# Last stage's projections as two halves of 264 columns, the samples' vectors by way of DRAM, and a planner that charges changes of tiling

**Profile.** How to read it: one execution, slowest core, us unless ns; L and a number is a source line. 1 busy time by engine, 2 the same in 40 slices (tenths; PEclk the granted TensorE clock), 3 DMA queues, 4 the chain that set the end, 5 groups by cost and what they waited for, 6 DMA issues and landing times.

```text
span 1768.7 us, 60653 instructions; the slowest of 8 cores (1760.3 to 1768.7 us)
## 1 busy us (share of the span) xinstructions
PE 1660.0 (94%) x23125; PEld 954.9 (54%) x23125; DVE 1142.4 (65%) x2364; ACT 1030.5 (58%) x1887; POOL 168.1 (10%) x213
## 2 busy tenths in 40 slices
PE   7898999899989999999999999999899999999998
PEld 3544555455555555555555555545456666666443
DVE  4665886677765888888989797988843222222443
ACT  4679888888876766767676766767531111111222
POOL 2000000000000001111111111110311111100000
PEclk9899999899999999999999999999999999999999
DMA  9732223022202021404040404040356565543442
GB/s 244 104 62 74 39 39 85 30 39 39 37 16 50 15 50 26 74 15 85 13 87 3 86 15 85 15 85 15 62 96 109 102 98 99 102 78 62 150 154 111
DMA packets 65857, 121.48 MB, mean 69 GB/s; under 512 B 39973, under 2 KB 40206, under 8 KB 62302
## 3 DMA queue, kind: packets, MB, share of 16 engines
q0 software_dynamic: 24512, 72.91, 25.0%
q1 hardware_dynamic: 41070, 44.70, 8.4%
HBM read 177.10 MB, written 13.47 MB: 108 GB/s over the span
## 4 chain that ended last, share of the span: by engine, by line
PE 74%; DVE 11%; issue 8%; ACT 5%; DMA 1%; DVEq 0%; ACTq 0%; SPq 0%
PE pb L1020 23%; PE pb L1236 12%; PE pb L1246 6%; PE pb L1277 6%; PE pb L949 4%; PE pb L1104 3%; PE pb L1123 3%; PE pb L1084 2%; PE pb L1110 1%; DVE s_ARENA L1802 1%; PE pb L1064 1%; PE pb L983 1%; PE pb L969 1%; PE pb L1172 1%; PE pb L1105 1%
## 5 line engine op out<-in xcount | busy, mean ns | idle before, releaser
L1020 PE MATMUL pb<-s_hTB,s_WB 128*128 128x512 bf16 x1536 | 394.8, 386 | 0.1
L1236 PE MATMUL pb<-s_hTB,s_WB 128*128 128x347 bf16 (+1 forms) x1440 | 214.8, 311 | 1.0 <-ACTq L1295 1.0
L1942 DVE TENSOR_TENSOR s_ARENA<-pb,s_ARENA 128x347 f32<-128x347 f32 (+1 forms) x96 | 49.8, 519 | 246.4 <-PE pb L1246 245.0
L1541 ACT ACTIVATE s_ARENA<-pb 128x347 f32<-128x347 f32 (+1 forms) x90 | 41.4, 461 | 283.8 <-PE pb L1236 283.8
L1020 PE MATMUL pb<-s_HA,s_WB 128*128 128x512 bf16 x768 | 197.8, 386 | 0.2 <-DVE s_shc L1676 0.2
L1020 PEld LDWEIGHTS pb<-s_hTB,s_WB 128*128 128x128 bf16 x1536 | 126.2, 99 | 126.2 <-issue 7.3
L1236 PEld LDWEIGHTS pb<-s_hTB,s_WB 128*128 128x128 bf16 x1440 | 140.7, 98 | 71.9 <-issue 1.4
L1415 ACT CAST s_ARENA<-pb 128x512 bf16<-128x512 f32 x192 | 109.9, 584 | 94.6 <-PE pb L1105 94.3
L747 POOL DMA_DIRECT2D s_WB<-w_in x106 | 57.1, 539 | 1028.9 <-PE pb L1020 424.9
L1246 PE MATMUL pb<-s_HA,s_ARENA 128*128 128x347 bf16 (+1 forms) x768 | 115.7, 311 | 0.0
L1422 ACT CAST s_ARENA<-pb 128x512 bf16<-128x512 f32 x160 | 93.7, 586 | 34.7 <-PE pb L1123 34.3
(11 more groups left out here) (268 smaller groups left out, 3388.5 us busy)
## 6 DMA issues: line engine op xcount, KB each, us to landing
s_WB<-w_in POOLq DMA_DIRECT2D x106, 512.0 KB, 6.0
s_hTB<-xprev SPq DMA_DIRECT2D x8, 1024.0 KB, 13.1
s_ARENA<-xown SPq DMA_DIRECT2D x8, 1024.0 KB, 5.2
s_hTB<-xown SPq DMA_DIRECT2D x8, 1024.0 KB, 5.3
yp<-s_hTB SPq DMA_DIRECT2D x16, 512.0 KB, 2.7
s_ARENA<-wout POOLq DMA_DIRECT2D x11, 512.0 KB, 7.3
s_ARENA<-swkv SPq DMA_DIRECT2D x8, 512.0 KB, 4.9
o_wkvs<-s_ARENA SPq DMA_DIRECT2D x8, 512.0 KB, 4.0
```

Source lines behind the costliest of these rows:

```text
L1020: i = pe.matmul(ps(key)[:, 0:PT], lhsT=wt[:, kc, :], rhs=HT[p // 2][:, kc, cols(p)], start=(kc == 0), stop=(kc == 15))
L1236: i = pe.matmul(ps(st, h)[:, 0:c.stop - c.start], lhsT=wt[:, kc, :], rhs=hTB[:, kc, c], start=(kc == 0), stop=(kc == 15))
```

**Timings so far.**

| what | value |
|---|---|
| median of 3 runs | 1771.46 us (1768.93 to 1822.88) |
| profiled execution, its own time | 1769.79 us |
| span of its slowest core | 1768.7 us (cores: 1760.3 to 1768.7) |
| TensorE matmul busy | 1660.0 us, 94% |
| TensorE weight load busy | 954.9 us, 54% |
| VectorE busy | 1142.4 us, 65% |
| ScalarE busy | 1030.5 us, 58% |
| GpSimd busy | 168.1 us, 10% |
| chain that ended last | PE 74%, DVE 11%, issue 8%, ACT 5%, DMA 1% |

**Computes.**

```python
h = rmsnorm(x, norm_g)
z = h @ w_in                                   # 2048 -> 10368 columns
z_sh, z_rg, z_lx, z_lg, z_m = split(z)
zs = z_sh + rwkv_mu * (z_prev - z_sh)          # token shift; samples: state_shift
r, k, v, zw, za = split(zs)
decay, a = f(zw), sigmoid(w_iclr0 + za @ w_iclr_up)
# RWKV-7, per token and head, S is 64 x 64:
S = S * d_t + (S a_t) b_t^T + v_t k_t^T ;  y_t = S r_t
o_r = (groupnorm(y) + bonus) * silu(z_rg)
# RG-LRU: causal convolution of z_lx, gates, linear scan
o_g = hseq * silu(z_lg)
merged = sigmoid(m_r) * (o_r @ w_out_rwkv) + sigmoid(m_g) * (o_g @ w_out_lru)
out = rmsnorm(x + merged @ w_out)
```

**Modification.** Three things. In stage 3 a weight tile meets the 528 columns (512 of tokens, 16 of samples) in two matmuls of 264, each half in its own bank, and what reads the banks reads halves. A sample vector set (6 x 16 rows of 128) is transposed once for each pair of heads, stored to DRAM as rows, and each of the five spread vectors is loaded from there by two DMAs that broadcast over 64 partitions, into two SBUF buffers; GpSimd's step and the matmuls with ones are gone. The planner charges TensorE for changes between whole, half and quarter tilings of the array, ranks steps by it, has new costs for many steps, and all of `LANES` is new; SyncE follows the plan's own order.

```diff
-AHEAD = 1.04
+AHEAD = 1.0369
 WARM = 0.5
+STAY, TURN = 0.0756, 0.11
+WHOLE = {"x", "xt", "xts", "st", "z24", "z", "lz", "rg", "lg", "me", "kks", "bos", "pm", "pv", "sb", "sr"}
+
+def tiling(st):
+    return "w" if st[0] in WHOLE else "l" if st[0] == "lora" else "q"
...
                 rank = x.place + SWITCH * (x.table is not None and x.table != loaded)
+                if e == "P":
+                    rank += STAY * (tiling(x.step) != shape)
...
+            if e == "P" and tiling(st) != shape:
+                us, shape = us + TURN, tiling(st)
...
         if samp:
+            pe(of("sr"), 0.25, "A", 0.3, (of("b2"), "A"), (("sr", 3, hp - 1), "S"), (("xts", 3), "D"))
+            op(of("sr"), "S", 2.5, (of("sr"), "A"))
             for i in range(5):
                 st = of("sb", i)
-                op(st, "G", 2, (of("b2"), "A") if i == 0 else (of("sb", i - 1), "P"), (("sb", 3, hp - 1, 4), "P"), (("xts", 3), "D"))
-                op(st, "P", 0.53, (st, "G"), banks=[("p", 2, 1, [(st, "D")])])
-                op(st, "D", (2.59, 1.36, 2.8, 3.0, 2.6)[i], (st, "P"), (of("sb", i - 1), "D"), (("sy", 3, hp - 1), "S"))
+                op(st, "S", 2.5, (of("sr"), "S"), (of("sb", i - 2), "D") if i > 1 else (("sb", 3, hp - 1, 3 + i), "D"),
+                   (("xts", 3), "D"))
+                op(st, "D", (2.35, 1.15, 2.35, 2.35, 2.35)[i], (st, "S"), (of("sb", i - 1), "D"), (("sy", 3, hp - 1), "S"))
...
+    HALF = NCOL // 2
+
+    def halves(p):
+        return [slice(0, HALF), slice(HALF, NCOL)] if SAMP[p] else [slice(0, PT)]
...
-        for st in plan.steps:
+        for st in plan.order["S"]:
...
+            elif k == "sr":
+                hp = st[2]
...
+                sp.wait_ge(*emptied(st))
+                sp.dma_start(out=rows_d[hp % 2].rearrange("h r k -> r h k"),
+                             in_=VROW[0:96, :].rearrange("q (h k) -> q h k", k=64)).then_inc(s("rows"), 16)
+            elif k == "sb":
+                hp, i5 = st[2:]
+                if i5 == 0:
...
+                    sp.wait_ge(s("rows"), 16 * (hp + 1))
+                q = 5 * hp + i5
+                if q > 1:
+                    sp.wait_ge(s("bc"), q - 1)
+                v0 = (0, 5, 1, 2, 3)[i5] * NS
+                for h2 in range(2):
+                    sp.dma_start(out=BCAST[q % 2][h2 * 64:(h2 + 1) * 64, :, :],
+                                 in_=rows_d[hp % 2, h2, v0:v0 + NS, :].partition_broadcast(64)).then_inc(
+                                     s("ld_bc%d" % (q % 2)), 16)
...
                 for kc in range(4 * q, 4 * q + 4):
-                    i = pe.matmul(ps(key)[:, 0:PT], lhsT=wt[:, kc, :], rhs=HT[p // 2][:, kc, cols(p)], start=(kc == 0),
-                                  stop=(kc == 15))
-                if q == 3:
-                    i.then_inc(fill(key), 1)
-                    if SAMP[p]:
-                        samples(key, 1, wt, hTB)
+                    for m, c in enumerate(halves(p)):
+                        i = pe.matmul(ps(key, m)[:, 0:c.stop - c.start], lhsT=wt[:, kc, :],
+                                      rhs=HT[p // 2][:, kc, first + c.start:first + c.stop], start=(kc == 0), stop=(kc == 15))
+                        if kc == 15:
+                            i.then_inc(fill(key, m), 1)
...
-            elif k == "sb":
-                hp, i5 = st[2:]
-                pe.wait_ge(s("dg"), 5 * hp + i5 + 1)
-                for hf in range(2):
-                    pe.wait_ge(*room(st, hf))
-                    pe.matmul(ps(st, hf)[:, 0:512], lhsT=ones_b[:], rhs=DG[:, hf * 512:(hf + 1) * 512], start=True,
-                              stop=True).then_inc(fill(st, hf), 1)
+            elif k == "sr":
+                hp = st[2]
+                pe.wait_ge(s("smp"), hp + 1)
+                pe.wait_ge(*room(st))
+                pe.transpose(ps(st)[0:96, 0:128], SMP2[:, hp % 3].rearrange("p i s -> p (i s)"), ident_f[:]).then_inc(fill(st), 1)
...
+                q = 5 * hp + i5
+                x = BCAST[q % 2]
+                dve.wait_ge(s("ld_bc%d" % (q % 2)), 32 * bcast_count(hp, i5))
+                if i5 in (0, 4):
+                    dve.tensor_tensor(out=T3, in0=SWt, in1=x, op=ALU.mult).then_inc(s("bc"), 1)
```

More of the change, by code:

```diff
@@ L47, in __init__ @@
         self.steps = []
-        self.order = {"P": [], "A": [], "D": []}
+        self.order = {"P": [], "A": [], "D": [], "S": []}
         self.bank = {}
@@ L204 @@
 HOPS = {"P": 0.25, "D": 0.11, "A": 0.1, "G": 0.1, "S": 0.1}
-LOAD, SWITCH = 1.29, 0.84
+LOAD, SWITCH = 1.29, 1.085
 def worklist():
@@ L256, in projection @@
                     banks.append(("z", 1, 1, done[:1]))
-                if q == 3 and (samp or k == "z" and g == (0,) and p == 2):
+                if q == 0 and samp or q == 3 and k == "z" and g == (0,) and p == 2:
                     banks.append(("m", 1, 1, done[-1:]))
-                op(st, "P", 0.9 + 0.6 * len(banks) * (q == 3), (of(k, *g, q - 1), "P"), (("z24", p), "P"), banks=banks)
+                op(st, "P", 0.9 if samp else 0.865 + 0.25 * len(banks), (of(k, *g, q - 1), "P"), (("z24", p), "P"), banks=banks)
         def pe(st, us, engine, us2, *after, ring="p", n=1, more=(), times=1, table=None):
@@ L271, in worklist @@
             projection("z", (g,), [(st, "D"), (st, "D")])
-            op(st, "A", 0.82 if samp else 0.58, (of("z", g, 3), "P"), done, (of("b2", back=1), "A"),
+            op(st, "A", 0.9 if samp else 0.58, (of("z", g, 3), "P"), done, (of("b2", back=1), "A"),
                (of(("bo", "kk", "bos")[g], back=1), "D"))
-            op(st, "D", 0.86 + 0.14 * samp + 0.06 * full + 0.46 * (full and g == 2), (st, "A"), *([(of("tk", 1, back=2), "P")] if g == 2 else []))
+            op(st, "D", 0.86 + 0.24 * samp + 0.06 * full + 0.46 * (full and g == 2), (st, "A"), *([(of("tk", 1, back=2), "P")] if g == 2 else []))
         st = of("lora")
-        op(st, "P", 0.45 if samp else 0.33, (("zl", p), "A"), banks=[("m", 2, 1, [(st, "A")])] + (
+        op(st, "P", 0.3 if samp else 0.21, (("zl", p), "A"), banks=[("m", 2, 1, [(st, "A")])] + (
             [("p", 2, 1, [(st, "A")])] if samp else []))
@@ L288, in worklist @@
                (("xts", 3), "D"))
-            pe(of("bos"), 1.16 if samp else 1.04, "D", 0.68 if samp else 0.61, (of("bo"), "D"), ring="m", n=1 + samp, more=[(of("sh", 2), "D"), (of("po", back=4), "D")])
+            pe(of("bos"), 1.07 if samp else 0.94, "D", 0.68 if samp else 0.61, (of("bo"), "D"), ring="m", n=1 + samp, more=[(of("sh", 2), "D"), (of("po", back=4), "D")])
         op(of("ex"), "A", 1.26, (of("cl"), "D"), done, table="E")
@@ L311, in worklist @@
             if lev < 5:
-                pe(of("ly", lev), 0.36, "A", 0.48, (of("ly", lev - 1), "A"), (of("lx", lev - 1, 0), "A"), (of("lx", lev - 1, 1), "A"),
+                pe(of("ly", lev), 0.26, "A", 0.48, (of("ly", lev - 1), "A"), (of("lx", lev - 1, 0), "A"), (of("lx", lev - 1, 1), "A"),
                    (of("lx", lev, 0), "P"), (of("lx", lev, 1), "P"))
-        pe(of("wv"), 0.36, "A", 0.48, (of("tk", 1), "D"), *[(of("am", 0, g), "D") for g in gs])
+        pe(of("wv"), 0.26, "A", 0.48, (of("tk", 1), "D"), *[(of("am", 0, g), "D") for g in gs])
         for g in range(2):
-            pe(of("ta", g), 0.34, "DA"[g == 0], (0.48, 0.6)[g], (of("lx", 5, 0), "A"), (of("wv"), "A"), chain_done, (of("ta", g - 1), "P"))
+            pe(of("ta", g), 0.24, "DA"[g == 0], (0.48, 0.6)[g], (of("lx", 5, 0), "A"), (of("wv"), "A"), chain_done, (of("ta", g - 1), "P"))
         ta = [(of("ta", 0), "A"), (of("ta", 1), "D")]
-        pe(of("pp"), 0.36, "D", 0.6, *ta, (of("tk", 0), "A"))
+        pe(of("pp"), 0.26, "D", 0.6, *ta, (of("tk", 0), "A"))
         if full:
-            pe(of("rt"), 0.36, "D", 0.6, *ta)
+            pe(of("rt"), 0.26, "D", 0.6, *ta)
         if p == 2:
@@ L330, in worklist @@
         projection("lz", (), [(st, "A"), (st, "A")])
-        op(st, "A", 0.6 if samp else 0.48, (of("lz", 3), "P"), (of("lc", back=1), "D"))
+        op(st, "A", 0.8 if samp else 0.48, (of("lz", 3), "P"), (of("lc", back=1), "D"))
         op(st, "D", 4.4 if samp else 3.25, (st, "A"), (of("lb", back=1), "A"), (of("lh", back=1), "D"))
@@ L348, in worklist @@
             projection("rg", (), [done[0], done[0]])
-            op(of("rs"), "A", 0.57 if samp else 0.5, (of("rg", 3), "P"), (of("po", back=1), "D"), table="S")
-            op(of("rs"), "D", 0.68 if samp else 0.6, (of("rs"), "A"))
-            pe(of("pv"), 1.16 if samp else 1.04, "A", 1.5 if samp else 1.3, (of("pm"), "A"), ring="m", n=1 + samp, table="E")
+            op(of("rs"), "A", 0.66 if samp else 0.5, (of("rg", 3), "P"), (of("po", back=1), "D"), table="S")
+            op(of("rs"), "D", 0.72 if samp else 0.6, (of("rs"), "A"))
+            pe(of("pv"), 1.07 if samp else 0.94, "A", 1.5 if samp else 1.3, (of("pm"), "A"), ring="m", n=1 + samp, table="E")
             op(of("pn"), "D", 0.68, (of("pv"), "A"))
-            op(of("po"), "D", 1.48, (of("pn"), "D"), (of("rs"), "D"), (of("bos"), "D"))
```

(155 more changed lines are left out.)

59 lines of the change are left out of this document (23 added, 36 removed), and 46 rows, old and new, of the table LANES.

**Estimate beforehand.** The matrix engine was taken to bound the kernel; sample columns 11 us, broadcast matmuls 15 to 24 and tiling changes 9 to 18 made 35 to 53 us, discounted to 33: 1738 us, range 1714 to 1764.

**After the run.** Faster: a run takes 3.2% less time than it did.

The changed kernel takes 1713.66 us (median of 4 runs, 1711.5 to 1716.33) against 1770.32 us for the kernel before on the same chip: ratio 0.9683 with a 95% interval of 0.9659 to 0.9707, so 56 us or 3.2% faster. In some executions of any of these kernels the cores of one die run at a lower granted clock and the time is some per cent longer: ratios and intervals leave these out, while the medians of times hold all executions. The profiled span of its slowest core (core 0) is 1715.3 us; the cores lie between 1702.9 and 1715.3.

What follows compares the result with a forecast made beforehand.

Steps and rivals of the forecast that it cites:

- 35 to 53 us of matrix time: Whole kernel: the matrix engine's saving from sample columns, broadcast matmuls and changes of tiling together.
- The matmuls with ones: Samples' vectors: 80 broadcast matmuls of 512 columns go, 26.3 us busy, about 17 us of pace; 15 to 24 us net.
- The halves: Projections with sample columns: two matmuls of 264 columns replace 512 and 16, saving 0.22 us in each of 49, 11 us.
- Changes of tiling: Whole kernel: about 0.09 us per change, the re-made order may drop some 100 to 200, saving 9 to 18 us.
- The discount: Last two stages: with 5% idle from dependencies and vector, 85% busy, a near second, only 33 us of the saving arrives.
- The DRAM path: Samples' vectors by DRAM: loads land 4.9 us after issue against 2.5 planned; vector may wait a few us per head pair.
- the strongest way to the other side: Vector's fixed order waits for late broadcasts, 2 us at each of 40 products: 80 us lost against 40 gained, 1810 us.
- faster by over 2%: Whole kernel: a time below 1736 us, chance 0.44.
- within 2%: Whole kernel: a time within 2% of the kernel before, chance 0.51.

**Why the time came out below the forecast.**

**The main cause: GpSimd no longer works beside VectorE.** The change moved the spreading of the samples' vectors from GpSimd to DMAs. In the kernel before, 40 builds of 1.9 us held VectorE instructions whose inputs all lie in SBUF: the 0.25 us scale between two steps of the recurrence lasted up to 2.35 us, and the matrix engine then idled, in the longest waits so long that its clock fell too. With 35 of GpSimd's 40 builds cut to a sixteenth and nothing else, the kernel before took 1739.0 us (33 us less, ratio 0.9813, 0.9795 to 0.9832); with the builds put back alone, for nobody's use, the changed kernel took 1750.39 us (36 us more; these builds ran 104 us in all, the old ones 77, so this is rather an upper bound). Of the 56 us, that is the larger part from both sides. The prediction had no such term: it read "GpSimd 10% busy" as idle and counted GpSimd's step only through the matmuls that used it. This is the step that failed. Of the 35 to 53 us of matrix time that the prediction counted, the runs found 18 to 25 us, so that the measured time still lies at the edge of its range is luck: a cause left out made up for terms that were too large. The sign in the profile before was there: one shape of VectorE instruction with a median of 254 ns and a maximum of 2349 ns.

The Trainium skill, "SBUF — State Buffer", section "SBUF: two separate sides", states that VectorE and GpSimd share a port pair as an exclusive lock: an instruction of VectorE in a two-port mode, or with two inputs in SBUF against a GpSimd instruction that reads SBUF, and one of GpSimd shut each other out for the whole instruction. The traces agree in what is stretched (330, 664 and 1840 ns instead of 254, 418 and 751 ns for inputs in SBUF, 275 ns unchanged with an input in PSUM). By the same section the instruction that starts first gets the port pair, and here the traces go both ways: at 1057.15 us a VectorE instruction that began 0.44 us after GpSimd's build outlasted it by 0.28 us (1.74 us instead of 0.42), but at 1003.80 us the held instruction began 0.35 us before GpSimd's in the record and still ended with it. A weight load issued by GpSimd ran just before, at 1003.60 for 0.53 us, and may be what held it first; no run tested that.

**The matmuls with ones: 17 to 26 us less 2 for the small transposes was the term; 81 of them put back alone cost 14 us** (1727.78 us, ratio 0.9762, 0.9745 to 0.9780, give or take 5), and 18 us in stages 2 and 3 on average of the cores. At the low end, within the uncertainty: at the pace of 217 ns they are 17.6 us, so time taken from the matrix engine at 95% busy comes nearly whole off the end.

**The halves: 11 us was the term, and undoing them costs 4 us** (1720.16 us, give or take 5; 7 us in the stretch of stages 2 and 3, and there on every core). The pace was right (265 ns of busy time for a pair of 264 columns against 254 ns for one of 512), so the term is too large in what reaches the end: matrix busy in stages 2 and 3 is 10 us less with the halves (705.4 against 715.4 us), matrix idle 3.6 us more (22.1 against 18.5). Twice as many waits for banks and readers that take each projection in two pieces would do that; no run separates them.

**Changes of tiling: 9 to 18 us over the whole kernel was the term, from 100 to 200 fewer.** The plan has 1071 instead of 1165, 94 fewer, an estimated 8 us at 0.09 us each (four matmuls of 512 columns took 0.96 us up to the next one of 64x64, 0.87 us at their pace). The Trainium skill, "TensorEngine Tiling (Array Packing)", section "Key Properties", has that a change of tiling mode drains the engine; an added time at the change agrees. No run shows these 8 us by themselves. The first matmul of stage 2 comes 8 and 12 us earlier on two cores, but only since 334 matmuls that used to stand before it are now done after it. The new order is tied to the new steps: with the old ones it makes the kernel 28 us slower (ratio 1.016, 1.0139 to 1.0180).

**The discount: "not all of it, 33 us" of 35 to 53.** It expected VectorE, 85% busy, to take over as the limit. But part of that 85% was waiting for GpSimd, counted as busy. VectorE's busy time fell with the builds (640.8 us to 609.8 us in stages 2 and 3 with GpSimd's work cut alone). In the changed kernel its share there is 85% where it was 83%, in a stretch 44 us shorter, and the matrix engine idles less: vector did not take over. The measured 1713.66 us lies 0.3 us below the range of 1714 to 1764 us and 24 us below the 1738 us named; "faster by over 2%", which came true, had a chance of 0.44 against 0.51 for "within 2%".

**The DRAM path and the strongest way to the other side (late broadcasts, 80 us lost):** the loads land 3.8 us after issue instead of the 2.5 planned, but hardly anything waits for it, for which the two buffers are the likely reason; VectorE waited once, 3.1 us, on the profiled core. The risk was real in kind and absent in size.

What the sum leaves: 33 to 36 us for GpSimd's builds, 14 and 4 us for the two other parts undone singly, are 51 to 54 us against 56 measured, with 5 or 6 us uncertainty on each single difference. They were never undone together, and nothing is left that would have to be the order's. Part of what the builds cost is the granted clock: five times between 780 and 1160 us, 92 us apart, it fell to about half (0.50 to 0.68 in windows of 2 us) right after the matrix engine had waited 1.9 to 2.0 us behind VectorE, where an instruction of 0.42 us lasted 1.73 or 1.74 us beside a build. With the builds cut, the same matmuls were busy 12 us less and no such window was left from 700 us on. What these windows lacked of the full clock in the kernel before adds up to an estimated 9 us (mean over the whole stretch 0.98 before, 1.00 after). The clock was not varied alone.

**What to carry to other kernels.**

An engine at 10% busy may still cost the busiest chain: look at the minimum, median and maximum of one shape of VectorE instruction, and if a few last as long as a GpSimd instruction beside them, move GpSimd's work to a DMA or to an engine with its own path before shaving matmuls. Busy time can hide waiting, so a discount made from busy shares ("the next engine is at 85%") may point the wrong way. An order made by a planner belongs to the steps it was made for: judge it only together with them.

**What the runs showed of the hardware.**

Beside a GpSimd elementwise instruction of 1.9 us over SBUF a VectorE instruction of 0.25 us lasted up to 2.35 us; of the 40 builds of one size the longest took 2.41 us and the median 1.90, so GpSimd may now and then wait too, which no run tested. The matrix engine, idle for 1.97 us at a time of full clock, came back at 0.58 and 0.56 of it for the next 4 us. Matmuls of 264 columns with a weight load each (98 ns recorded) cost 132 ns of busy time each, where 254 ns for 512 columns make an estimated 131, so the loads stayed hidden. A 128 KB broadcast of DRAM rows over 64 partitions landed 3.8 us after issue (median of 80).
